# Decode attention: page decays and new-key scores computed ahead of the key pages, softmax divided out after the value products, value pages in free weight slots

## The diff under test

The decays `nl_past`, `nl_new` are made ahead of the loop, in memory of their own (the queries apart keep `qz`); the decay products of the pages and the new keys' products run ahead of the first key page and open the PSUM accumulation. The first prompt scores run ahead of the transposition of the new values. The exponentials of the decoded rows are transposed undivided, and the outputs of the value products are multiplied with the reciprocal sums. Half of the heads' squares and sums go to the softmax, half between the value pages. The value ring has 14 buffers: four raw weight slots hold pages 3 to 6, issued between key pages, and the weights of the second turn of the mLSTM projection are loaded into those slots behind value products.

```diff
--- before.py
+++ after.py
...
             lf_past = l_("lf_past", [P, NB * NPG, H])
-            nl_past = l_("nl_past", [P, NPG, NB * SM])
+            qz = l_("qz", [P, NPG, NB * SM])
+            nl_past = xt[:, :, :].rearrange("p r t -> p (r t)")[:, 0:NPG * NB * SM].rearrange("p (c n) -> p c n", c=NPG)
             nl_new = l_("nl_new", [SM, NB * SM])
...
                 Sm, PT = p_("Sm", [P, 2, 384]), p_("PT", [P, 2, 384])
-            qz = nl_past
             pz, out_rows = kpT[:, 0, :].rearrange("p (r n) -> p r n", r=4), kpT[:, 1, 0:2 * HD]
             flat = [x[:, :, :].rearrange("p h t -> p (h t)") for x in (qa, ka)]
-            v_page = ([kn[:, i, :] for i in range(3)] + [page[:, (NB * NPG + i) % 3, :] for i in range(3)]
+            v_page = ([kn[:, i, :] for i in range(3)] + [w_raw[:, i, :] for i in range(SLOTS)] + [page[:, (NB * NPG + i) % 3, :] for i in range(3)]
                       + [x[:, i * H * HD:(i + 1) * H * HD] for x in flat for i in range(2)])
...
             eng.wait_ge(w_used, (turn + g.turns) * 2 + 2)
+    def v_loaded(p):
+        slot = p % VRING
+        if 7 <= slot < 10:
+            i = (NB * NPG + slot - 7) % 3
+            return sem(f"page_loaded{i}"), 16 * (len(range(i, NB * NPG, 3)) + 1)
+        return sem(f"v_loaded{slot}"), 16 * (p // VRING + 1)
     X_OP = (mem[0]["x"], (xm_hi, xm_lo), mem[1]["x"])
...
             if meanwhile:
-                for kt in range(2):
-                    load_turn(g.turn + kt, range(SLOTS), lambda s: columns(w, col, g.width)(kt * SLOTS + s))
+                load_turn(g.turn, range(SLOTS), columns(w, col, g.width))
                 meanwhile()
+                for s in range(SLOTS):
+                    sp.wait_ge(sem("sample_pv"), 3 + s + 1)
+                    load_turn(g.turn + 1, [s], lambda s: columns(w, col, g.width)(SLOTS + s))
                 load_group(g, g.turn, columns(w, col, g.width), start=2)
...
         def load_pages():
-            for p in range(3, NB * NPG):
+            def keys(p):
                 sp.wait_ge(sem("kpT_done"), 2 * (p - 2))
                 load_page(A["cache_k"], p, page[:, p % 3, :], sem(f"page_loaded{p % 3}"))
-            for p in range(NB * NPG):
-                if p == 0:
-                    sp.wait_ge(out_stored, 6 * 16)
-                if 3 <= p < 6:
-                    sp.wait_ge(sem("kpT_done"), 2 * (NB * NPG - 5 + p))
-                if p == 6:
-                    sp.wait_ge(sem("sT_done"), NB * NPG + 1)
+            def values(p):
+                load_page(A["cache_v"], p, v_page[p % VRING], v_loaded(p)[0])
+            for p in range(3, 6):
+                keys(p)
+            for s in range(SLOTS):
+                sp.wait_ge(w_hi_ready, groups["in_m"].turn * SLOTS + (s + 1))
+                sp.wait_ge(w_lo_ready, groups["in_m"].turn * SLOTS + (s + 1))
+                values(3 + s)
+                keys(6 + s)
+            sp.wait_ge(out_stored, 6 * 16)
+            for p in range(3):
+                values(p)
+                keys(10 + p)
+            for p in range(13, NB * NPG):
+                keys(p)
+            for p in range(7, 10):
+                sp.wait_ge(sem("kpT_done"), 2 * (NB * NPG - 9 + p))
+                values(p)
+            sp.wait_ge(sem("sT_done"), NB * NPG)
+            sp.wait_ge(sem("new_keys"), 1)
+            for p in range(10, NB * NPG):
                 if p >= VRING:
                     sp.wait_ge(sem("sample_pv"), p - VRING + 1)
-                load_page(A["cache_v"], p, v_page[p % VRING], sem(f"v_loaded{p % VRING}"))
+                values(p)
         def state_traffic():
...
             nc.scalar.copy(kpT[:, p % 2, 0:512], ps[:, 5, :]).then_inc(sem("kpT_lo"), 1)
+        def ya_square(j):
+            act.wait_ge(sem("ya_ready"), j + 1)
+            act.wait_ge(sem("sum_done"), SUM_Y + j - 3)
+            nc.scalar.activation(sq_ring[(SUM_Y + j) % 4][:, 0:TP], ya[:, j, 0:TP], ACT.Square).then_inc(sem("sq_ready"), 1)
         for h in range(H):
...
             keys_copy(2 * h + 1)
+        for j in range(4):
+            ya_square(j)
+        act.wait_ge(sem("o_done"), H)
         act.wait_ge(sem("sample_max"), 1)
         for g2 in range(2):
-            for k, (c0, src) in enumerate(((0, ps[:, 6, g2 * 256:(g2 + 1) * 256]), (256, ps[:, 5, g2 * SM:(g2 + 1) * SM]))):
+            for k, (c0, src) in enumerate(((0, ps[:, 6, g2 * 256:(g2 + 1) * 256]), (256, ps[:, 1, 384 + g2 * SM:384 + (g2 + 1) * SM]))):
                 nc.scalar.activation(Ps[:, g2, c0:c0 + src.shape[-1]], src, ACT.Exp, bias=nmx[:, 0, g2:g2 + 1],
...
         nc.scalar.copy(PTs[:, :], ps[:, 0, :]).then_inc(sem("sample_pT_ready"), 1)
-        nc.scalar.copy(PTn[:, :], ps[0:SM, 1, 0:256]).then_inc(sem("sample_pT_ready"), 1)
-        for j in range(H):
-            act.wait_ge(sem("ya_ready"), j + 1)
-            act.wait_ge(sem("sum_done"), SUM_Y + j - 3)
-            nc.scalar.activation(sq_ring[(SUM_Y + j) % 4][:, 0:TP], ya[:, j, 0:TP], ACT.Square).then_inc(sem("sq_ready"), 1)
+        nc.scalar.copy(PTn[:, :], ps[0:SM, 2, 256:512]).then_inc(sem("sample_pT_ready"), 1)
+        for j in range(4, H):
+            ya_square(j)
         act.wait_ge(sem("ya_ready"), H + 1)
...
                 one_hot[:, b, 0:NB].unsqueeze(1).unsqueeze(3).to_broadcast([P, H, NB, TS]), ALU.mult).then_inc(sem("qz_ready"), 1)
+        nc.vector.tensor_scalar(nl_new[:, :].rearrange("p (h s) -> p h s", h=H),
+                                LF[0:SM, 2, 0:H].unsqueeze(2).to_broadcast([SM, H, SM]), -1.0, None, ALU.mult)
+        dve.wait_ge(sem("lf_past_loaded"), 16 * NB * NPG)
+        for c in range(NPG):
+            last = nc.vector.tensor_scalar(
+                nl_past[:, c, :].rearrange("p (h b q) -> p h b q", b=NB, h=H),
+                lf_past[:, :, :].rearrange("p (b c) h -> p h b c", c=NPG)[:, :, :, c].unsqueeze(3)
+                .to_broadcast([P, H, NB, TS]), -1.0, None, ALU.mult)
+        last.then_inc(sem("nl_ready"), 1)
         dve.wait_ge(sem("qk_normed"), 2 * H)
...
                 o_copy(h - 1)
-        o_copy(H - 1)
-        nc.vector.tensor_scalar(nl_new[:, :].rearrange("p (h s) -> p h s", h=H),
-                                LF[0:SM, 2, 0:H].unsqueeze(2).to_broadcast([SM, H, SM]), -1.0, None, ALU.mult)
-        dve.wait_ge(sem("lf_past_loaded"), 16 * NB * NPG)
         dve.wait_ge(sem("sT_done"), NB * NPG)
-        for c in range(NPG):
-            last = nc.vector.tensor_scalar(
-                nl_past[:, c, :].rearrange("p (h b q) -> p h b q", b=NB, h=H),
-                lf_past[:, :, :].rearrange("p (b c) h -> p h b c", c=NPG)[:, :, :, c].unsqueeze(3)
-                .to_broadcast([P, H, NB, TS]), -1.0, None, ALU.mult)
-        last.then_inc(sem("nl_ready"), 1)
-        dve.wait_ge(sem("sample_logits"), 1)
         nc.vector.tensor_reduce(mx[:, 0, :], ps[:, 6, :].rearrange("p (g s) -> p g s", g=2), AX.X, ALU.max)
-        link(nc.vector.tensor_reduce(mx[:, 1, :], ps[:, 5, 0:2 * SM].rearrange("p (g s) -> p g s", g=2), AX.X, ALU.max))
+        link(nc.vector.tensor_reduce(mx[:, 1, :], ps[:, 1, 384:448].rearrange("p (g s) -> p g s", g=2), AX.X, ALU.max))
         link(nc.vector.tensor_tensor(mx[:, 0, :], mx[:, 0, :], mx[:, 1, :], ALU.max))
         nc.vector.tensor_scalar(nmx[:, 0, :], mx[:, 0, :], -1.0, None, ALU.mult).then_inc(sem("sample_max"), 1)
+        o_copy(H - 1)
         dve.wait_ge(sem("sample_exp"), 4)
         link(nc.vector.tensor_tensor(rden[:, 0, :], den[:, 0, :], den[:, 1, :], ALU.add))
-        link(nc.vector.reciprocal(rden[:, 0, :], rden[:, 0, :]))
-        for g2 in range(2):
-            nc.vector.tensor_scalar(Ps[:, g2, :], Ps[:, g2, :], rden[:, 0, g2:g2 + 1], None,
-                                    ALU.mult).then_inc(sem("sample_p"), 1)
+        nc.vector.reciprocal(rden[:, 0, :], rden[:, 0, :])
         r_s, R_s = (x[:, TP:T].rearrange("h (b t) -> h b t", t=TS) for x in (r_row, R_row))
...
         dve.wait_ge(sem("sample_pv"), NB * NPG)
-        nc.vector.tensor_copy(out_rows, ps[:, 2, 0:2 * HD]).then_inc(sem("out_rows_ready"), 1)
+        for g2 in range(2):
+            ins = nc.vector.tensor_scalar(out_rows[:, g2 * HD:(g2 + 1) * HD], ps[:, 2, g2 * HD:(g2 + 1) * HD],
+                                          rden[:, 0, g2:g2 + 1], None, ALU.mult)
+        ins.then_inc(sem("out_rows_ready"), 1)
         dve.wait_ge(out_stored, 6 * 16)
...
                 turn_products(g, g.turn + i * g.turns, g.index + i, kt, xm_hi, xm_lo, kt == 0, kt == g.turns - 1, xr, beside)
-        pe.wait_ge(sem("in_a_read"), 1)
         def natural(src, bank0, made, read=None):
...
                 ins.then_inc(sem(made), 1)
-        pe.wait_ge(sem("neg_c_ready"), 1)
-        natural(lambda h, c, n: ya[:, h, c:c + n], 2, "vT_done")
-        pe.wait_ge(sem("vn_ready"), 6)
+        add = dict(start=False, stop=True, skip_group_check=True)
         def scores(h):
...
             ins.then_inc(sem("s_done"), 1)
+        def new_keys():
+            for h in range(H):
```

(74 more changed lines are left out.)

## What the kernel has to compute

```
# prompt: causal softmax over 256 rows, scores biased by the summed log forget gates
bias = swapaxes(cq, 1, 2)[:, :, :, None] - swapaxes(ck, 1, 2)[:, :, None, :]
p = softmax(where(causal, q @ k * ATTN_SCALE + bias, -inf)); out = p @ v
# decoded rows: past keys and values come from a paged cache
c_all  = cumsum(concatenate([lf_past, logf], axis=1), axis=1)
s_past = q @ k_past * ATTN_SCALE + c_new[..., None] - c_past[:, :, None, :]
s_new  = q @ k * ATTN_SCALE + c_new[..., None] - c_new[:, :, None, :]   # lower triangle of 4 x 4
p = softmax(concatenate([s_past, s_new], axis=-1))
out = p[..., :P] @ v_past + p[..., P:] @ v
y_a = rmsnorm(out, g_out_a)        # then the output projection, beside the mLSTM heads
```

## The kernel as it stood

| what | before |
|---|---|
| time, median of 3 | 2325.99 us |
| the profiled execution's own time | 2325.39 us |
| its span | 2323.8 us |
| TensorE busy, matmuls | 2287.5 us (98%) |
| VectorE busy | 1228.8 us (53%) |
| ScalarE busy | 842.9 us (36%) |
| DMA, mean rate | 165 GB/s |
| granted TensorE clock, mean | 0.995 |
| attention in the chain of waits | about 1029.9 to 1110.6 us |

### Its profile

The page is one execution under the profiler, slowest core; times in us unless marked ns, Lnnn a source line. Parts: engine busy times, 40 slices in busy tenths (PEclk is TensorE's granted clock), DMA queues, the critical chain, the costliest instruction groups (busy, mean ns, idle before and its releaser), DMA issues.

```text
span 2323.8 us, 47995 instructions
## 1 busy us (share of the span) xinstructions
PE 2287.5 (98%) x17805; PEld 2243.9 (97%) x17805; DVE 1228.8 (53%) x1908; ACT 842.9 (36%) x1109; POOL 50.3 (2%) x84
## 2 busy tenths in 40 slices
PE   9999999999999999989999999999999999999998
PEld 8999999999999999987999989999999999999997
DVE  6554544355445455466357776655554434554443
ACT  4333333333333343333234433533333333333332
POOL 2000000000000010010000110000000000000000
PEclk9999999999999999999999999999999999999999
DMA  6555555555554454556455455555555555555443
GB/s 169 179 166 164 163 164 176 166 167 165 171 165 163 162 154 147 172 176 233 130 168 169 140 147 175 156 176 167 165 163 163 172 171 166 168 164 169 165 163 131
DMA packets 176901, 384.05 MB, mean 165 GB/s; under 512 B 19133, under 2 KB 44853, under 8 KB 176501
## 3 DMA queue, kind: packets, MB, share of 16 engines
q1 hardware_dynamic: 173888, 375.99, 51.4%
q0 software_dynamic: 2512, 5.57, 0.8%
q10 hardware_dynamic: 416, 1.32, 0.2%
HBM read 373.09 MB, written 9.70 MB: 165 GB/s over the span
## 4 chain that ended last, share of the span: by engine, by line
PE 95%; DVE 2%; ACT 1%; DMA 1%; issue 1%; SPq 0%; ACTq 0%; POOL 0%; DVEq 0%; POOLq 0%
PE ps L1757 30%; PE ps L1755 30%; PE ps L1756 29%; DVE w_lo L978 1%; PE ps L1991 1%; ACT w_hi L607 0%; PE ps L2004 0%; DMA x_rows<-in_x_sample 0%; PE ps L1779 0%; PE ps L1825 0%; DMA page<-in_cache_v 0%; PE ps L1826 0%; PE ps L1832 0%; PE ps L2291 0%; PE ps L1962 0%
## 5 line engine op out<-in xcount | busy, mean ns | idle before, releaser
L978 DVE TENSOR_TENSOR w_lo<-w_raw,w_hi 128x1024 fp32r<-128x1024 f32 (+2 forms) x698 | 789.8, 1172 | 983.7 <-ACT w_hi L607 982.3
L607 ACT CAST w_hi<-w_raw 128x1024 fp32r<-128x1024 f32 (+2 forms) x698 | 670.5, 1008 | 1289.2 <-PE ps L1757 1283.7
L1755 PE MATMUL ps<-x_hi,w_hi 128*128 128x288 f32 (+1 forms) x2752 | 813.5, 296 | 3.2 <-DVE X L1211 1.5
L1757 PE MATMUL ps<-x_hi,w_lo 128*128 128x288 f32 (+1 forms) x2752 | 814.4, 296 | 0.0
L1756 PE MATMUL ps<-x_lo,w_hi 128*128 128x288 f32 (+1 forms) x2752 | 808.2, 294 | 0.0
L1755 PEld LDWEIGHTS ps<-x_hi,w_hi 128*128 128x128 f32 x2752 | 518.2, 188 | 4.9 <-DVE X L1211 2.0
L1756 PEld LDWEIGHTS ps<-x_lo,w_hi 128*128 128x128 f32 x2752 | 522.0, 190 | 0.1
L1757 PEld LDWEIGHTS ps<-x_hi,w_lo 128*128 128x128 f32 x2752 | 516.9, 188 | 0.0
L1755 PE MATMUL ps<-hid_hi,w_hi 128*128 (+1 forms) x1376 | 405.8, 295 | 1.4 <-DVE X L1211 1.4
L1757 PE MATMUL ps<-hid_hi,w_lo 128*128 (+1 forms) x1376 | 407.2, 296 | 0.0
L1756 PE MATMUL ps<-hid_lo,w_hi 128*128 (+1 forms) x1376 | 404.1, 294 | 0.0
(11 more groups left out here) (486 smaller groups left out, 1431.9 us busy)
## 6 DMA issues: line engine op xcount, KB each, us to landing
w_raw<-in_w_down SPq DMA_DIRECT2D x178, 512.0 KB
w_raw<-in_w_gate SPq DMA_DIRECT2D x320, 256.0 KB
w_raw<-in_w_up SPq DMA_DIRECT2D x320, 256.0 KB
w_raw<-in_w_in SPq DMA_DIRECT2D x64, 512.0 KB
w_raw<-in_w_in SPq DMA_DIRECT2D x64, 384.0 KB
page<-in_cache_k SPq DMA_DIRECT2D x16, 512.0 KB, 3.5
w_raw<-in_w_out SPq DMA_DIRECT2D x16, 512.0 KB
w_raw<-in_w_gate SPq DMA_DIRECT2D x32, 192.0 KB
```

The lines of the kernel that those rows point to most:

```text
L607: nc.scalar.copy(w_hi[:, slot, 0:width], w_raw[:, slot, 0:width]).then_inc(w_hi_ready, 1)
L978: nc.vector.tensor_tensor(w_lo[:, slot, 0:width], w_raw[:, slot, 0:width], w_hi[:, slot, 0:width].bitcast(F32), ALU.subtract).then_inc(w_l ...
L1755: mm(out, hi, x_hi[:, k, :], start=first and pair == 0 and s == slots[0], stop=False)
L1757: ins = mm(out, lo, x_hi[:, k, :], start=False, stop=last and pair == 1 and s == slots[-1])
```

## Forecast, written ahead of the run

TensorE was taken to bound the kernel nearly everywhere, but to wait where the change acts. The terms 4 + 5 + 2 + 1.5 - 1 = 11.5 us saved gave 2314.5 us, with 2310.5 to 2319 in 8 of 10 cases.

## Measured

The edit hardly moved the run time (-0.37%).

The changed kernel takes 2317.72 us (median of six runs) against 2325.97 us before (six runs): 8.25 us less. The ratio of their times is 0.9963, with a 95% interval of 0.9953 to 0.9973, which is 8.6 us of 2326; the differences that are read from a ratio lie a little beside those of the medians. Its profiled execution took 2320.72 us, with a span of 2319.1 us, and is the longest of the six; the first row of the second fence shows one reason.

What follows compares the result with a forecast made beforehand.

Steps and rivals of the forecast that it cites:

- Softmax: After the last page scores: with products moved and division dropped, value products begin 7.7 us later, not 11.7; 4 us saved.
- Value pages: Value products: six of sixteen pages loaded after the last scores, not ten; 9.5 us against 14.7, 5 us saved.
- Clock behind the attention: Behind the value-page wait: granted clock of 0.60 for 4.90 us returns without the wait; about 2 us saved.
- Beginning: Ahead of the key loop: moved products and earlier first scores fill TensorE's holes; loop starts perhaps 1.5 us earlier.
- Key pages late through the interleaved value pages: Key loop: value pages go between key pages, and second-turn weights come late; 1 us subtracted.
- the way to slower: Key loop: seven key pages late by about 2.5 us each, 17.5 us lost against 12.5 gained, 2331 us; slower 0.03.

## Afterwards

### Why the prediction was right, but for two of its terms

The forecast was 2314.5 us with a range of 2310.5 to 2319 us; 2317.72 us was measured. It summed five terms, four gains and one loss.

- **Softmax, 4 us: right.** Value products were to start 7.7 us behind the last page scores instead of 11.7; they start 7.89 us behind them. The moved products are what is shown of it: the maxima of the logits start 0.02 us behind the last scores instead of 5.64, and of these 5.62 us 1.77 come back behind them, where row sums and four moved head sums now hold TensorE. With the decay and new-key products put back behind the loop the kernel took 2324.17 us against 2327.63 us before, so it lost more than half of the gain; in its trace, the slowest of ten runs, a lower clock has a part in that. That the dropped division saved anything is not shown: the reciprocals end at 1088.97 us, and TensorE's row sums let it transpose the weights only at 1090.52, so a division of 0.38 us as before would have been hidden, by estimate.
- **Value pages, 5 us: right in size, with a small wait that came for it.** Sixteen pages were to take 9.5 us instead of 14.7; in the trace the products end 9.24 us behind the first (1102.81 less 1093.57). The page that the prediction has holding the products for 6.61 us took that from issue to landing; TensorE stood idle for pages for 2.9 us. The rest of the 5.42 us is some 1.6 us of four head sums that now run earlier (0.39 us each by the rows of before), and 0.6 us of the last page's products, which took 1.12 us at the low clock instead of 0.48. VectorE's gate rows, which the page wait had covered, then hold the outputs, so that the saving up to their transposition is 4.58 us. Put behind the outputs, they free 1.0 us there.
- **Clock behind the attention, 2 us: right.** It was granted 0.60 for 4.90 us before and is 1.00 now; it is 1.00 there too with the ring of fourteen alone, and 0.50 with the change and a ring of ten.
- **Beginning, 1.5 us earlier: wrong, and this is the step that failed by the most.** The loop over key pages starts 12.46 us behind the last input matmul, not 11.16: 1.3 us later, in two traces. The prediction took the idle time of one stretch as room for the moved 3.5 us and left out that the clock could change. TensorE did fill its holes, but from 1036 to 1042 us the granted clock fell to as low as 0.50, and 1.7 us went, by 1.00 less the clock in each 2 us. In the one trace where the same products ran at a clock of 1.00 (the changed kernel with a ring of ten) the loop starts 10.84 us behind, which is still only 0.3 us gained. Without the products, with the clock at 1.00 up to the loop, it starts after 9.04 us. So there was less room than was taken: they cost 1.8 us there at the full clock, and 3.4 us with the fall.
- **Key pages late through the interleaved value pages, 1 us subtracted: wrong, nothing was lost.** The loop takes 42.07 us against 42.03, so the way to slower, with key pages some 2.5 us late each, isn't there. The late weights of the next projection cost nothing either: TensorE is busy for all of the 10 us from 1105 to 1115.

By the traces the five come to 3.85 + 4.58 + 2.0 - 1.30 - 0.04 = 9.1 us (with the 0.21 us of the outputs' transposition 9.3), not 11.5. The beginning is 2.8 us short of its term and the value pages 0.4, and the 1 us that was subtracted for nothing makes good for a part of it; that is luck, and the wide range took up the rest. The runs show 8.25 us at first and 10 us where both kernels were run again (0.9958). The changed kernel alone ranged from 2316.41 to 2320.72 us in its first six runs, at mean granted clocks of 0.996 to 0.994, so the runs can't tell 8 us from 10.

The main cause of the 8.25 us is thus not one wait but two parts of similar size, which the runs allow to add. Value products start 3.85 us earlier behind the last scores, since the maxima don't wait for the decay products any more (0.02 us instead of 5.64). And no value page holds the products: TensorE's 2.9 us of waiting for pages are gone, the products end 5.42 us sooner behind their start (4.58 us at the transposition of the outputs), and the clock stays up behind them (2 us). The changed kernel with the ring put back to ten buffers saved 4.2 us by its ratio, the kernel before with the ring of fourteen alone 3.0 us, both together 8.6 us (0.9963). An earlier softmax is worth something even with the small ring, since the last pages are issued when products free their buffers: the last one landed 13.5 us behind the first product before, and 13.8 us behind it with the early softmax and ten buffers.

What stays open is why the clock falls in the beginning: it did so in all four traces that have both the moved products there and the ring of fourteen, and not in the one with the ring of ten, whose weights of the second turn were being loaded then. But with the ring of fourteen and the products behind the loop it fell as well, to 0.61 from 1042 to 1044 us, and with the old order and the ring of fourteen alone it stayed at 1.00. So neither the moved products nor the ring explains it by itself, and one trace is too little to say that the loads matter.

### What to carry to other kernels

A wait for a buffer of a ring starts from the instruction that frees the buffer: ask where that instruction will stand after the change before calling another gain swallowed by the wait. Filling an engine's idle time with work taken from a later stage is worth the time that the work took there, less what the fuller stage grows by: here some 4.7 us behind the last scores by estimate (6.0 us without the 1.3 that the low clock cost there), less 1.8 us of growth at the full clock and 3.4 us where the clock fell. When a DMA leaves the chain, look for what other engines do beside it in the trace of before: here 1.0 us of VectorE's gate rows came into the chain in its place. And a transfer's length in the chain is not the time that an engine waited for it, 6.61 us against 2.9 in all here.

### What the runs showed of the hardware

The granted clock fell while TensorE was busy without a hole: in the changed kernel it is 1.00 from 1030 to 1036 us with 1.94 to 2.00 us busy of every 2, and 0.50 from 1038 to 1040. What ran ahead of the fall, from 1032.2 us on, were 24 transpositions (2.84 us) and 32 products with 32 columns. Before the change, with holes of 0.8 to 2.8 us in the same place, it stayed at 1.00. But being busy without a hole is not what all falls have in common: with the products behind the loop TensorE was busy for 0.97 and 0.07 us of the 2 us stretches from 1038 and from 1040, and the clock was 0.61 in the next one. A pair of decay products took 0.43 us at the low level and 0.22 at the full one; the Trainium skill's page "TensorE: Matmul & The Clock Gate", section "What's actually happening", names 1.2 and 2.4 GHz as the two states, and the trace agrees, with that factor of two.
